# Hybrid decoder step: sample values among product pieces, moved taps and decay sums, two bank sets for the first units

### What is the reference?

```python
proj = h @ W['w_in'][l]          # 1024 -> 7680 columns
# A) gated linear recurrence, 4 heads of 128
log_f = jax.nn.log_sigmoid(fa)   # b = cumsum(log_f) inside each chunk
# att[t,s] = sum_d q[t,d] k[s,d] exp(b[t,d]-b[s,d]);  oa = att @ v + (q*exp(b)) @ S
oa = _rmsnorm(oa, W['a_norm'][l]) * jax.nn.silu(ga)
# B) stick-breaking attention, 8 heads of 64
z = q @ k.T * 64**-0.5 + bias
tail = reversed_cumsum(log_rest) - log_rest
A = jnp.where(mask, jnp.exp(log_beta + tail), 0.0)
ob = A @ v                       # the new tokens also see 256 cached positions each
# C) causal depthwise convolution, 31 taps, 512 channels
u = ua * jax.nn.sigmoid(ug)
c[t] = sum_w u_full[t + w] * conv_w[w] + conv_b
```

### Which lines change?

The values of the sample sequences (16 page products per group) are issued two at a time after each of the three products of a block, in one unit piece of three blocks, where they had stood alone. The convolution of the new tokens becomes four products and a reduction, where each tap had its own small instruction. Ten of the 31 large taps, and the new tokens' convolution, move from the stick-breaking steps into the level loop. The logarithm of f moves from behind the stick-breaking steps into steps 12 to 14, its decay sum into steps 15 and 16. The gate's sigmoid comes after the other two, and its product after the first difference. The first five units alternate between two sets of three banks. The stores of the convolution move behind the next load.

```diff
-                             ((6, 0, 4), (7, 4, 8)), ((8, 0, 4), (9, 4, 5), (10, 5, 8)),
+                             ((6, 0, 4), (7, 4, 8)), ((8, 0, 3), (9, 3, 6), (10, 6, 8)),
...
-CONV_TAPS = (3,) * 8 + (1,) * 7 + (0, 0)
+CONV_TAPS = (2,) * 8 + (1,) * 5 + (0,) * 4
+LATE_TAPS = (2, 2, 2, 2, 2, 0, 0)
...
+            def first_unit(u, ks):
+
+                if 0 in ks:
+                    pe.wait_ge(w_split, u + 1)
+                    if u > 1:
+                        pe.wait_ge(staged.sem, u - 1)
+                mm = product(pe, u % 2, ks, KD, hh, hl, 3 * (u % 2))
+                if KD - 1 in ks:
+                    mm.then_inc(unit_done, 1)
...
-            def sample_values(p):
+            def unit_with_values(u, p, ks):
+
+                pages = [(b, g) for b in range(NSEQ) for g in range(NPG)]
+                w_hi, w_lo = slot_of(u % 2)
                 ats_ready.wait(pe, p, 1)
                 pe.matmul(ps[:, 6, 256:320], vtok[0:SM, 8, :], ats[0:SM, 2, :], start=True, stop=False,
                           skip_group_check=True)
-                for b in range(NSEQ):
-                    for g in range(NPG):
-                        mm = pe.matmul(ps[:, 6, 256 + 8 * b:264 + 8 * b], vsv[:, b, g, :], ats[:, g, 8 * b:8 * b + 8],
-                                       start=False, stop=(b == NSEQ - 1 and g == NPG - 1), skip_group_check=True)
+                n = 0
+                for k in ks:
+                    for w, x in ((w_hi, hh), (w_hi, hl), (w_lo, hh)):
+                        for g in range(G):
+                            pe.matmul(ps[:, g, 0:GW], w[:, k, :], x[:, k, g * GW:(g + 1) * GW],
+                                      start=(k == 0 and w is w_hi and x is hh), stop=(k == KD - 1 and w is w_lo))
+                        for b, page in pages[n:n + 2]:
+                            mm = pe.matmul(ps[:, 6, 256 + 8 * b:264 + 8 * b], vsv[:, b, page, :],
+                                           ats[:, page, 8 * b:8 * b + 8], start=False,
+                                           stop=(b == NSEQ - 1 and page == NPG - 1), skip_group_check=True)
+                        n += 2
                 mm.then_inc(os_done.sem, 1)
...
-                staged.wait(pe, p, -2)
+                staged.wait(pe, p, -1)
                 turn9(vT, 5).then_inc(v_turned.sem, 1)
...
+                    if s == 12:
+                        staged.wait(act, p, 1)
+                        u_ready.wait(act, p, 1)
+                        ch.link(act.activation(ug[:, :], fT[:, :], ACT.Abs))
+                    if s == 13:
+                        ch.link(act.activation(ug[:, :], ug[:, :], ACT.Exp, scale=-1.0))
+                    if s == 14:
+                        act.activation(ug[:, :], ug[:, :], ACT.Ln, bias=1.0).then_inc(t1_ready.sem, 1)
...
-                t1 = A(B_T1, T)
-                ch.link(act.activation(t1, fT[:, :], ACT.Abs))
-                ch.link(act.activation(t1, t1, ACT.Exp, scale=-1.0))
-                act.activation(t1, t1, ACT.Ln, bias=1.0).then_inc(t1_ready.sem, 1)
                 arg_ready.wait(act, p, 16)
                 act.activation(A(B_W[0], T), qA[:, :], ACT.Sigmoid)
-                act.activation(A(B_W[1], T), gA[:, :], ACT.Sigmoid)
                 act.activation(A(B_KK, T), fT[:, :], ACT.Sigmoid, scale=-1.0).then_inc(sig_ready.sem, 1)
+                act.activation(A(B_W[1], T), gA[:, :], ACT.Sigmoid).then_inc(g_sig.sem, 1)
...
+                def sample_taps():
+
+                    ob_stored.wait(dve, p, 16)
+                    prod = A(A_OB, SM * CW).rearrange("p (b t w) -> p b t w", b=NSEQ, t=TS)
+                    for t in range(TS):
+                        ins = dve.tensor_tensor(prod[:, :, t, :], us[:, :, t:t + CW],
+                                                cwp[:, 0:CW].unsqueeze(1).broadcast_to([P, NSEQ, CW]), ALU.mult)
+                    ch.link(ins)
+                    ch.link(dve.tensor_reduce(cs, prod, AXIS.X, ALU.add))
+                    ch.mark(dve.tensor_scalar(cs, cs, cwp[:, CW:CW + 1], None, ALU.add))
...
-                        ins = dve.scalar_tensor_tensor(cs, us[:, :, w:w + TS], cwp[:, w:w + 1], cs, ALU.mult, ALU.add)
...
+                    if s == 15:
+                        t1_ready.wait(dve, p, 1)
+                        ch.link(dve.scalar_tensor_tensor(ua[:, :], fT[:, :], 0.0, ug[:, :], ALU.min, ALU.subtract))
+                    if s == 16:
+                        dve.tensor_tensor_scan(ua[:, :], keep[:, :], ua[:, :], 0.0, ALU.mult, ALU.add)\
+                            .then_inc(b_ready.sem, 1)
...
+                    if j == 1:
+                        sample_taps()
+                    for _ in range(LATE_TAPS[j]):
+                        tap()
```

More of the change, by code:

```diff
@@ L11 @@
 ACT = mybir.ActivationFunctionType
+AXIS = mybir.AxisListType
 P = 128
@@ L277, in build @@
         t1_ready = S("f_log", 1)
-        sig_ready = S("sigmoids", 1)
+        sig_ready, g_sig = S("sigmoids", 1), S("gate_sigmoid", 1)
         ia_turned, va_staged = S("ia_turned", 1), S("va_staged", 1)
@@ L504, in group @@
                 store_gate(7)
[L505 to L511, removed]
                 wait_apart(sp, av_done.at(p, 8))
@@ L535, in group @@
                 following(0)
+                wait_apart(sp, conv_done.at(p, 1))
+                sp.dma_start(dr["c_d"][bass.ds(p * P, P), :], A(A_ACC, T)).then_inc(conv_stored.sem, 16)
+                sp.dma_start(dr["conv_p"][bass.ds(p * P, P), :],
+                             A(A_U + TP, PAD)).then_inc(conv_stored.sem, 16)
+                sp.dma_start(dr["conv_s"][bass.ds(p * P, P), :, :],
+                             A(A_US, NSEQ * (PAD + TS)).rearrange("p (b t) -> p b t", b=NSEQ)[:, :, TS:])\
+                    .then_inc(conv_stored.sem, 16)
                 if not more:
@@ L680, in _ @@
                 pe.wait_ge(h_ready, k + 1)
-                unit_part(0, 0, (k,))
+                first_unit(0, (k,))
             for u in range(1, PRE):
-                unit_part(u, 0, range(KD))
+                first_unit(u, range(KD))
             vtok = A(A_VT, 9 * P).rearrange("p (n d) -> p n d", n=9)
@@ L806, in group @@
                         u, a, b = A_PARTS[s]
-                        unit_part(PRE + u, p, range(a, b))
+                        if s == 9:
+                            unit_with_values(PRE + u, p, range(a, b))
+                        else:
+                            unit_part(PRE + u, p, range(a, b))
                     if s == 2:
@@ L815, in group @@
                         sample_turn(p)
-                    if s == 9:
-                        sample_values(p)
                 staged.wait(pe, p, 3)
@@ L1085, in _, with stage @@
                 act.activation(hh[:, f, :], xT[:, f, :], ACT.Copy).then_inc(h_hi_set, 1)
-            def stage(u, p, dst, scale=None):
+            def stage(u, p, dst, scale=None, b0=0):
                 act.wait_ge(unit_done, p * PER + (u + 1))
-                ins = (act.activation(v3(dst), psg(0), ACT.Copy) if scale is None else
-                       act.activation(v3(dst), psg(0), ACT.Copy, scale=scale))
+                ins = (act.activation(v3(dst), psg(b0), ACT.Copy) if scale is None else
+                       act.activation(v3(dst), psg(b0), ACT.Copy, scale=scale))
                 ins.then_inc(staged.sem, 1)
@@ L1100, in _ @@
             for u in range(PRE):
-                stage(u, 0, *B_DST[u])
+                stage(u, 0, *B_DST[u], b0=3 * (u % 2))
             act.wait_ge(staged.sem, PRE)
@@ L1220, in group @@
                 b_ready.wait(act, p, 1)
-                act.activation(A(B_QB, T), A(B_B, T), ACT.Exp).then_inc(eb_ready.sem, 1)
+                act.activation(A(B_QB, T), ua[:, :], ACT.Exp).then_inc(eb_ready.sem, 1)
                 qk_ready.wait(act, p, 1)
@@ L1516, in tap @@
                         ch.wait()
-                        ch.mark(dve.scalar_tensor_tensor(ca, up[:, w:w + TP], cwp[:, w:w + 1], ca, ALU.mult, ALU.add))
-                        ins = dve.scalar_tensor_tensor(cs, us[:, :, w:w + TS], cwp[:, w:w + 1], cs, ALU.mult, ALU.add)
-                    else:
-                        ch.mark(dve.tensor_scalar(ca, up[:, 0:TP], cwp[:, 0:1], cwp[:, CW:CW + 1], ALU.mult, ALU.add))
-                        ins = dve.tensor_scalar(cs, us[:, :, 0:TS], cwp[:, 0:1], cwp[:, CW:CW + 1], ALU.mult, ALU.add)
+                        ins = dve.scalar_tensor_tensor(ca, up[:, w:w + TP], cwp[:, w:w + 1], ca, ALU.mult, ALU.add)
+                    else:
+                        ins = dve.tensor_scalar(ca, up[:, 0:TP], cwp[:, 0:1], cwp[:, CW:CW + 1], ALU.mult, ALU.add)
                     if w == CW - 1:
@@ L1559, in group @@
                         dve.tensor_tensor(zs, zs, ls, ALU.subtract).then_inc(args_ready.sem, 1)
-                assert taps[0] == CW
                 a_ready.wait(dve, p, 16)
@@ L1566, in group @@
                 os_done.wait(dve, p, 1)
```

(15 more changed lines are left out.)

### What does the profiler show before the change?

How to read it: one execution, slowest core, us unless ns; L and a number is a source line. 1 busy time by engine, 2 the same in 40 slices (tenths; PEclk the granted TensorE clock), 3 DMA queues, 4 the chain that set the end, 5 groups by cost and what they waited for, 6 DMA issues and landing times.

```text
span 2142.3 us, 31923 instructions
## 1 busy us (share of the span) xinstructions
PE 2035.3 (95%) x12798; PEld 1947.0 (91%) x12798; DVE 1164.4 (54%) x1291; ACT 589.8 (28%) x826; POOL 576.0 (27%) x396
## 2 busy tenths in 40 slices
PE   7999999999999999999998999899999999999997
PEld 5988899888988889888998999799999999999996
DVE  4198654985468853886636762753332323333246
ACT  4135522454234632346223431520000000000002
POOL 1221121211221211222113334123242332424334
PEclk9998999999999999999999999999999999999998
DMA  4131213202131121312235434121111111111114
GB/s 153 45 98 40 74 30 93 92 30 73 41 114 50 40 73 41 122 41 64 101 109 184 133 107 144 60 67 50 40 54 44 39 49 34 54 39 54 44 40 172
DMA packets 208082, 157.13 MB, mean 73 GB/s; under 512 B 15714, under 2 KB 194530, under 8 KB 207970
## 3 DMA queue, kind: packets, MB, share of 16 engines
q1 hardware_dynamic: 207970, 155.54, 23.3%
HBM read 120.16 MB, written 35.35 MB: 73 GB/s over the span
## 4 chain that ended last, share of the span: by engine, by line
PE 76%; DVE 11%; ACT 6%; issue 5%; SPq 2%; DMA 1%; POOL 0%; POOLq 0%; DVEq 0%; ACTq 0%
PE psum L438 63%; PE psum L768 3%; DVE arena L1517 2%; PE psum L406 1%; PE psum L722 1%; PE psum L712 1%; PE psum L750 1%; PE psum L701 1%; DVE arena L1518 1%; DVE arena L1552 1%; PE psum L670 1%; SPq L479 1%; DVE arena L1534 1%; SPq L477 1%; DMA w_raw<-in_w_pb 1%
## 5 line engine op out<-in xcount | busy, mean ns | idle before, releaser
L438 PE MATMUL psum<-h_hi,w_hi 128*128 128x352 f32 x2352 | 526.1, 332 | 20.1 <-DVE h_lo L1464 8.4
L438 PE MATMUL psum<-h_lo,w_hi 128*128 128x352 f32 x2256 | 490.9, 326 | 0.0
L438 PE MATMUL psum<-h_hi,w_lo 128*128 128x352 f32 x2256 | 490.2, 325 | 0.0
L438 PEld LDWEIGHTS psum<-h_hi,w_hi 128*128 128x128 f32 x2352 | 400.2, 191 | 43.5 <-issue 30.6
L438 PEld LDWEIGHTS psum<-h_hi,w_lo 128*128 128x128 f32 x2256 | 391.0, 190 | 0.0
L438 PEld LDWEIGHTS psum<-h_lo,w_hi 128*128 128x128 f32 x2256 | 388.2, 190 | 0.0
L380 POOL CAST w_hi<-w_raw 128x1024 fp32r<-128x1024 f32 x60 | 73.4, 1223 | 831.1 <-PE psum L438 813.0
L396 POOL CAST w_hi<-w_raw 128x512 fp32r<-128x512 f32 (+1 forms) x106 | 83.5, 788 | 651.0 <-PE psum L438 537.2
L1415 ACT ACTIVATE hid_hi<-hid 128x1056 fp32r<-128x1056 f32 x30 | 32.7, 1090 | 626.3 <-DVE hid L1809 621.0
L398 POOL TENSOR_TENSOR w_lo<-w_raw,w_hi 128x512 fp32r<-128x512 f32 (+1 forms) x106 | 181.4, 1712 | 8.5
L1517 DVE SCALAR_TENSOR_TENSOR arena<-arena,conv_w_now 128x1024 f32<-128x1024 f32 x120 | 179.8, 1499 | 3.1
(11 more groups left out here) (300 smaller groups left out, 2861.0 us busy)
## 6 DMA issues: line engine op xcount, KB each, us to landing
w_raw<-in_w_in SPq DMA_DIRECT2D x60, 512.0 KB, 3.9
w_raw<-in_w_ff SPq DMA_DIRECT2D x32, 512.0 KB, 4.0
w_raw<-in_w_ff SPq DMA_DIRECT2D x64, 256.0 KB, 2.7
g_d<-gate_logits SPq DMA_DIRECT2D x24, 528.0 KB, 3.0
gates<-g_d SPq DMA_DIRECT2D x24, 528.0 KB, 3.7
arena<-in_xT SPq DMA_DIRECT2D x8, 528.0 KB, 6.6
x_again<-in_xT SPq DMA_DIRECT2D x1, 4224.0 KB, 13.9
x_d<-x_again SPq DMA_DIRECT2D x3, 1408.0 KB, 5.4
```

The source lines that it names most:

```text
L438: mm = pe.matmul(ps[:, b0 + g, 0:GW], w[:, k, :], x[:, k, g * GW:(g + 1) * GW], start=(k == 0 and w is w_hi and x is xh), stop=(k == kt - ...
```

### How fast was the old version?

| what | before |
|---|---|
| time, median of 3 runs | 2147.68 us (2145.99 to 2148.48) |
| span of the profiled execution | 2142.3 us |
| TensorE matmul busy | 2035.3 us, 95% |
| weight load busy | 1947.0 us, 91% |
| VectorE busy | 1164.4 us, 54% |
| ScalarE busy | 589.8 us, 28% |
| GpSimd busy | 576.0 us, 27% |
| DMA | 157.13 MB, 73 GB/s |

### What happened to the run time?

New time over old: 0.9758, so faster.

The changed kernel takes 2089.38 us (median of 4 runs, 2087.54 to 2092.66); the kernel before took 2146.84 us beside it. The ratio is 0.9758 with a 95% interval of 0.9739 to 0.9776: 2.4% faster, about 52 us. The forecast was 2119 us, 28 us faster, with 2102 as its lower bound. Ratios leave out executions more than 1.5% above the fastest of their kernel, in this document a single slow one of 2158.88 us.

A forecast was written before the change was run, and what follows sets the result against it. TensorE, busy for 95% of the span, was taken to bound the kernel. Terms of 5 + 17 + 8 = 30 us took 2147.7 to 2118 us; the forecast was 2119 us, range 2102 to 2137, with chance 0.87 of faster.

The forecast's parts named there:

- Two bank sets for the first units, 5 us once: Before the group loop: one unit's copy runs under the next, removing four TensorE waits of about 1.2 us, 5 us once.
- Logarithm of f, its decay sum and the sigmoids' order, 17 us: Behind stick-breaking: the 3.1 us wait before the first level product goes, plus 1 to 1.7 us clock cost; 4 x 4.2 us.
- Two taps fit, so nothing is charged: Level loop: VectorE pauses of 6.4 us at two levels take in the moved taps; no cost counted.
- Stick-breaking steps, 8 us from shorter waits: Transposes wait 22.0 us for ScalarE exponentials behind VectorE; moving ten taps and small sample taps away counted as 8 us.
- 0 to 1 us a group for the dealing: Sample values dealt among product pieces: same instructions, 0 to 1 us a group, none counted in the sum.
- The strongest way to a slower end: Late-step activations cost 13 us, small products' exposed weight loads 13 us, only 17 us return: about 2157 us; slower chance 0.07.

### Why was the prediction right about the way and too small in size?

The main cause of the result, and of the miss, is that TensorE's clock no longer falls in the stick-breaking steps of the four groups. Before, TensorE spent 44 us of these steps at a granted clock of 0.50 (1.2 GHz); after, none. The steps became 37.6 us shorter (591.4 to 553.8 us): TensorE is busy for 22.5 us less in them with as good as the same matmuls, which is what 44 us at half pace cost, and idle for 15.0 us less. So three fifths of the gain there are faster products and two fifths are waiting that went away. Over the whole span the mean granted clock rose from 0.976 to 0.992, about 69 us less at 1.2 GHz (103 to 33 us). The rest of that lies behind these steps: 17 us around the first level product, and some us at the end of the groups.

Two parts of the change had to come together for it. Moving ten convolution taps out of these steps took away the wait at the transpose of step 8: 2.5 to 2.7 us in the kernel before, 2.3 us with the taps alone put back, 3.9 to 4.2 us with the dealing alone. At its end or behind it the clock fell in two of the four groups of the kernel before and in all four of the other two kernels. Dealing the sample values among the large products took away a burst of 32 small instructions, together with a wait of 0.5 to 1.7 us ahead of it. In all twelve groups of the three traces that have the burst, the clock was down during it. Each part alone leaves the other: with the taps alone moved the kernel took 0.997 of the time before, with the dealing alone 1.011 of it. With the values put back into one burst the changed kernel took 2113.2 us in place of 2089.4, 24 us more (27 by the ratios), with 34 us at 0.50 back in these steps; 6.6 us of that loss are longer waits. With the ten taps put back it took 2098 to 2099 us in two executions and 2121 us in two. The profiled one of 2121 us has 65 us at 0.50 in these steps. The number of matmuls is 12798 in all of these kernels.

| kernel | span | at 0.50 in the stick-breaking steps | waits of the transposes there |
|---|---|---|---|
| before | 2142.3 us | 44 us | 22.0 us |
| changed | 2085.7 us | 0 us | 3.4 us |
| changed, values in one burst | 2111.1 us | 34 us | 10.0 us |
| changed, ten taps put back | 2118.9 us | 65 us | 12.6 us |
| changed, logarithm of f put back | 2103.9 us | 0 us | 3.4 us |
| before, dealing alone | 2155.9 us | 89 us | 22.1 us |
| before, dealing with a longer piece ahead | 2142.0 us | 51 us | 19.6 us |
| before, taps alone moved | 2130.3 us | 31 us | 10.0 us |

The Trainium skill, on the page "TensorE: Matmul & The Clock Gate", section "HAM oscillation — how this bites in real kernels", describes this pattern for a wait on transfers: each round's wait throttles the engine again, and the work behind it starts cold. Here the traces agree in part, for waits on another engine: in the first group of the kernel before the granted clock was 0.50 from 1.1 us after the 2.7 us wait, but behind waits of 2.5 and 2.7 us in the second and third groups it stayed at 1.00. The same page, section "Part 1: The HAM clock gate", says that the gate follows how busy the engine has been. In the trace with the taps alone moved the clock fell 2.5 us into the burst although the matmul records fill that stretch without a gap, so the busy line of a profile alone does not show what the gate will do.

Point by point, as the prediction put it:

- Two bank sets for the first units, 5 us once: right. The four waits of 1.2 us are gone and the first group starts 5.7 us earlier.
- Logarithm of f, its decay sum and the sigmoids' order, 17 us, of which 12.5 us were a wait and the rest a lowered clock in the first level product: right. With the logarithm and its decay sum alone put back the kernel is 17 us slower (19 by the ratios), the wait of 12.4 us is back, and that product is busy 13.0 us in place of 8.1 us in all.
- "Two taps fit, so nothing is charged" in the level loop: wrong. The level stretch takes 67.3 us in the first group, and 64.9 us with the taps put back, so the taps cost 2.4 us a group, near 10 us in all if the other groups are like it. VectorE's pauses of 6.4 us were there. But two taps, the new tokens' convolution and instructions that run long beside GpSimd leave it almost no pause there, and TensorE waits 6.7 us on its merges and products.
- Stick-breaking steps, 8 us from shorter waits, and 0 to 1 us a group for the dealing with "none in the sum": the step that failed. These 8 us measured 37.6 us. The waits were sized too low: those before the transposes fell from 22.0 to 3.4 us, and TensorE is idle for 15.0 us less. The other 22.5 us, a clock that no longer falls, were put at nothing: the prediction priced the waits as waits only, and the dealing as the same instructions in another order. It had used the lowered clock for the first level product (3.48 against 1.79 us) and did not look for it at the other waits and at the burst. There, in the first group, 32 instructions took 5.5 us, and the large products behind them ran 0.88 us apart per three instead of 0.49.
- The strongest way to a slower end was ScalarE's three extra activations, 13 us, and exposed weight loads, 13 us. It did not come. The stick-breaking stretch of the first group is 139.1 us with the activations in it and 138.6 us without, 0.5 us. The small products cost 0.44 us per four when dealt at the full clock (0.925 us a round against 0.485 without them). The burst took no more while the clock was at 1.00 (20 of its products in 2.00 us, with the taps alone moved), so the dealing won by the clock and not by a cheaper order.

The terms add up to the 56.6 us between the two spans: 5.7 us at the first units, 37.6 us in the stick-breaking steps, 10.6 us in the level stretches (12.5 us of waiting and 4.8 us of busy time gone, 6.7 us of new waits), and 2.7 us in the rest. Against the forecast, the first units and the logarithm of f came as priced, and the two errors, 30 us too little in the stick-breaking steps and 7 to 10 us not charged in the level loop, are of opposite sign.

What stays open: why the clock fell behind the same wait in some groups and not in others, which property of the mixture keeps it down once it has fallen, and whether this burst alone, with no wait ahead of it, brings it down. In the changed kernel another run of small products did so once with no wait ahead, at 323 us, and the 1.6 us waits of its level loop did not. A kernel with the burst and no wait was not tried.

### What carries over to other kernels?

Before pricing a reordering on TensorE, lay the granted clock beside the instructions of one round: a short wait or a run of tiny products can cost itself and then the time that the large products behind it take at half pace. Look for every cause of a fallen clock in the same place: here taking one of two away won 0.3%, and taking the other away lost 1.1%. Read more than one round, since the first was not like the others here. Where a program's executions scatter while another's do not, compare their mean clocks before looking for other reasons.

### What did the runs show of the hardware that was not expected?

A mixture of three large products and four small ones mostly kept the level of the clock that it began with. With the dealing alone the clock stayed at 0.50 from about 170 to 191 us while the matmul records were full. Of ten groups in three traces where the mixture began at 0.50, nine stayed there to its end and one came back after a round. In all ten groups that began at 1.00 it stayed at 1.00.

One and the same program, the dealing with the longer piece ahead, took 2125.80 us at a mean clock of 0.986 and 2155.10 us at 0.968. The share at half pace differs by 3.6%, 77 us, which can explain up to 39 us; 29 us were measured.

A VectorE subtraction of 128x512 that takes 0.68 us took 2.50 us, and one of 128x528 took 2.89 us against 0.70, where GpSimd's subtraction ran beside them; two taps took 4.71 us in place of 2.59. GpSimd's timeline in the level loop of the changed kernel (start us, us, instruction):

```profile
249.00 2.40 POOL L384 TENSOR_TENSOR w_lo<-w_raw,w_hi 128x1024 fp32r<-128x1024 f32 x1
...
263.88 2.38 POOL L384 TENSOR_TENSOR w_lo<-w_raw,w_hi 128x1024 fp32r<-128x1024 f32 x1
...
280.58 3.25 POOL L384 TENSOR_TENSOR w_lo<-w_raw,w_hi 128x1024 fp32r<-128x1024 f32 x1
```

Each starts within 1 us of a long VectorE instruction (249.45, 263.94 and 281.50 us) and runs beside it. A pause on VectorE is therefore worth less than its length where such a GpSimd instruction falls into it.
